# Expert stage of a two-block transformer kernel: blocks of 64 rows with both halves in one stationary tile, in place of 128 rows

## The diff under test

- A block has 64 rows. The gathered rows are turned into 64 columns; their high parts take columns 0 to 63 and their low parts columns 64 to 127 of one stationary tile `xgT`. Gate and up then need two matmuls for each of 8 chunks, against the high and against the low weights. Rows 0 to 63 of the result hold the high half's part and rows 64 to 127 the low half's.
- ScalarE copies both results out of PSUM. Eight small plain 32-bit matmuls against `fold` (two identities of 64 on top of each other) turn them and add the two halves. SiLU and product then act on the turned tiles of 128 x 256, and the hidden rows need no turn of their own.
- The down product has four chunks. The first two (`SPLIT_D`) remain three `float32r` matmuls with split weights; the last two are one plain 32-bit matmul each for every half of the columns, on the unsplit weights.
- The host stores each expert matrix in the order of the tiles, so a partition's share of a 1 MB load is one run of 8 KB in HBM, in place of four runs of 2 KB (gate, up) or two of 4 KB (down).
- The most further blocks rise from 8 to 16 (`OVB = OVER + 1`), run only if an expert has more than 64 rows; the routing arithmetic is adapted to 64.

```diff
-OVER = 7
+TB = 64
+OVER = 15
+SPLIT_D = 2
...
-                    src = {"G": w_gate, "U": w_up, "D": w_down}[w][e].rearrange("(k p) n -> p k n", p=P)
-                    n, lo = src.shape[1] // 2, LOADED[w] + 2048 * h
-                    sp.dma_start(arena[:, lo:lo + 2048].rearrange("p (k n) -> p k n", k=n), src[:, n * h:n * h + n, :]
-                                 ).then_inc(MS["w" + w][h], 16)
+                    src = {"G": w_gate, "U": w_up, "D": w_down}[w][e]
+                    lo = LOADED[w] + 2048 * h
+                    sp.dma_start(arena[:, lo:lo + 2048], src[:, 2048 * h:2048 * h + 2048]).then_inc(MS["w" + w][h], 16)
...
-                nc.scalar.activation(xgT[u % 2][0], PS[:, 0:2, :].rearrange("p c (a b) -> p (c a) b", b=P),
-                                     ACT.Identity).then_inc(MS["xea"], 1)
+                nc.scalar.activation(xgT[u % 2][:, :, 0:TB], turned[:, :, 0:TB], ACT.Identity).then_inc(MS["xea"], 1)
+
+            def copy_g(i, u):
+                act_e.wait_ge(MS["useG"], lin(i, u, 2, 2))
+                nc.scalar.activation(gsb, PS[:, 2, :], ACT.Identity).then_inc(MS["gc"], 1)
+
+            def copy_u(i, u):
+                act_e.wait_ge(MS["useU"], lin(i, u, 2, 2))
+                nc.scalar.activation(usb, PS[:, 3, :], ACT.Identity).then_inc(MS["uc"], 1)
 
             def silu(i, u):
-                act_e.wait_ge(MS["useG"], lin(i, u, 2, 2))
+                act_e.wait_ge(MS["gu"], lin(i, u, 1, 1))
                 act_e.wait_ge(MS["hm"], lin(i, u, 1, 0))
-                nc.scalar.activation(hsilu, PS[:, 2, :], ACT.Silu).then_inc(MS["sl"], 1)
+                nc.scalar.activation(sT, PS[:, 4, 0:4 * TB], ACT.Silu).then_inc(MS["sl"], 1)
+
+            def h_high(i, u):
+                act_e.wait_ge(MS["hm"], lin(i, u, 1, 1))
+                nc.scalar.activation(hTs[0][:, 0:SPLIT_D, :], hT[:, 0:SPLIT_D, :], ACT.Identity
                                      ).then_inc(MS["he"], 1)
...
             def moe_a(i, u, prev, next_):
                 xgt_a(i, u + 1)
                 if prev:
-                    ht_copy(i, u - 1)
-                highs("U", i, u)
+                    silu(i, u - 1)
+                highs("U", i, u, range(2))
                 if prev:
-                    highs("D", i, u - 1)
-                silu(i, u)
+                    h_high(i, u - 1)
+                highs("U", i, u, range(2, 4))
+                if prev:
+                    highs("D", i, u - 1, range(SPLIT_D))
+                copy_g(i, u)
                 if next_:
-                    highs("G", i, u + 1)
+                    highs("G", i, u + 1, range(2))
+                copy_u(i, u)
+                if next_:
+                    highs("G", i, u + 1, range(2, 4))
                 if prev:
                     y_a(i, u - 1)
...
-                        ins = mm3(PS[:, bank, :], [x[:, c, :] for x in xgT[u % 2]],
-                                  (high(w, k)[:, of], low(w, k)[:, of]),
-                                  start=(c == 0), stop=(c == 7))
+                        mm(PS[:, bank, :], xgT[u % 2][:, c, :], high(w, k)[:, of], start=(c == 0), stop=False)
+                        ins = mm(PS[:, bank, :], xgT[u % 2][:, c, :], low(w, k)[:, of], start=False, stop=(c == 7))
                     if k % 2:
                         ins.then_inc(MS["use" + w], 1)
 
-            def turn_h(i, u):
-                pe.wait_ge(MS["hm"], lin(i, u, 1, 1))
-                pe.wait_ge(MS["hl"], lin(i, u, 1, 0))
-                for c in range(4):
-                    ins = nc.tensor.transpose(PS[:, 4, c * P:c * P + P], hsb[u % 2][:, c * P:c * P + P], ident)
-                ins.then_inc(MS["ht"], 1)
+            def turn_gu(i, u):
+                pe.wait_ge(MS["uc"], lin(i, u, 1, 1))
+                pe.wait_ge(MS["hm"], lin(i, u, 1, 0))
+                for j, buf in enumerate((gsb, usb)):
+                    for c in range(4):
+                        ins = mm(PS[:, 4, (4 * j + c) * TB:(4 * j + c) * TB + TB], buf[:, c * P:c * P + P], fold,
+                                 start=True, stop=True)
+                ins.then_inc(MS["gu"], 1)
...
+                    if k < SPLIT_D:
+                        pe.wait_ge(MS["lowD"], lin(i, u, SPLIT_D, k + 1))
+                    else:
+                        pe.wait_ge(MS["wD"][k // 2], lin(i, u, 16, 16))
                     for j in range(2):
                         of = slice(T * j, T * j + T)
-                        ins = mm3(PS[:, 5 + j, :], [x[:, k, :] for x in hT[u % 2]],
-                                  (high("D", k)[:, of], low("D", k)[:, of]),
-                                  start=(k == 0), stop=(k == 3))
+                        out = PS[0:TB, 5 + j, :]
+                        if k < SPLIT_D:
+                            ins = mm3(out, [x[:, k, :] for x in hTs], (high("D", k)[:, of], low("D", k)[:, of]),
+                                      start=(k == 0), stop=False)
+                        else:
+                            ins = mm(out, hT[:, k, :], loaded("D", k)[:, of], start=(k == 0), stop=(k == 3))
...
+def expert_rows(w):
+
+    n = w.shape[1] // P
+    return np.ascontiguousarray(w.reshape(NEXP, n, P, -1).transpose(0, 2, 1, 3)).reshape(NEXP, P, 4096)
```

More of the change, by code:

```diff
@@ L227, in build @@
         ysb = (xflat[:, 2 * D:3 * D], xflat[:, 3 * D:4 * D])
-        xgT = [[xh[:, 4 * u + 2 * j:4 * u + 2 * j + 2, :].rearrange("p a b -> p (a b)").rearrange(
-            "p (a b) -> p a b", b=P) for j in range(2)] for u in range(2)]
-        hT = [[whi[:, u, T * j:T * j + T].rearrange("p (a b) -> p a b", b=P) for j in range(2)] for u in range(2)]
+        xgT = [xh[:, 2 * u:2 * u + 2, :].rearrange("p a b -> p (a b)").rearrange("p (a b) -> p a b", b=P)
+               for u in range(2)]
+        turned = PS[:, 0:2, :].rearrange("p c (a b) -> p (c a) b", b=P)
+        gsb, usb = xn[:, 4, :], xn[:, 5, :]
+        sT = xn[:, 6, 0:4 * TB]
+        hT = xn[:, 6, 4 * TB:8 * TB].rearrange("p (a b) -> p a b", b=TB)
+        hTs = [whi[:, 0, 4 * TB * j:4 * TB * j + 4 * TB].rearrange("p (a b) -> p a b", b=TB) for j in range(2)]
         ftmp = sb("ftmp", [P, 2, T])
@@ L292, in build @@
         idyi = sb("idyi", [P, 2], I32)
[L293 to L298, removed]
+        hidf = hid[:, :, :, :].rearrange("p a b c -> p (a b c)")
+        hid_i = hidf.bitcast(I32).unsqueeze(2)
+        tabx, taby = hid_i[0:TB, 0:NBLK, :], hid_i[0:TB, NBLK:2 * NBLK, :]
+        fold = hidf[:, 2 * NBLK:2 * NBLK + TB]
+        ovi = sb("ovi", [P, 24], I32)
+        Ab = hidf[:, 2 * NBLK + TB:2 * NBLK + 2 * TB].bitcast(BF16).rearrange("p (q e) -> p q e", e=NEXP)
+        sq2b = sq2[:, :, :].rearrange("p a b -> p (a b)").bitcast(BF16)
+        rankoh = sq2b[:, 0:8 * TB].rearrange("p (j s) -> p j s", s=TB)
+        blkoh = sq2b[:, 8 * TB:8 * TB + 24 * NBLK].rearrange("p (j c b) -> p j c b", c=3, b=NBLK)
         reach = ftmp[:, 0, 0:8 * (NBLK + 1)].rearrange("p (j b) -> p j b", b=NBLK + 1)
@@ L311, in build @@
             "go", "gx", "gy", "lgT", "lgs", "tr", "te", "hd", "lg", "rq", "rp", "A", "rk", "ro", "oh",
-            "tb", "ti", "xt", "xea", "xev", "sl", "hm", "ht", "he", "hl", "yea", "yev", "gf", "fa", "fs", "ff",
+            "tb", "ti", "xt", "xea", "xev", "gc", "uc", "gu", "sl", "hm", "he", "hl", "yea", "yev", "gf", "fa", "fs",
+            "ff",
             "useG", "useU", "useD", "highG", "highU", "highD", "lowG", "lowU", "lowD")}
@@ L341, in overflow @@
         def overflow(eng):
-            return eng.If(eng.value_load(ovi[0:1, 8:9], min_val=0, max_val=OVER) > 0)
+            return eng.If(eng.value_load(ovi[0:1, 16:17], min_val=0, max_val=OVER) > 0)
         def nth(name, l, n):
@@ L605, in gather @@
                 pool.sem_inc(MS["go"], 1)
-                nc.gpsimd.tensor_copy(idxi[:, u % 2:u % 2 + 1], tabx[:, i * 2 + u, :]).then_inc(MS["gx"], 1)
+                nc.gpsimd.tensor_copy(idxi[0:TB, u % 2:u % 2 + 1], tabx[:, i * 2 + u, :]).then_inc(MS["gx"], 1)
                 pool.wait_ge(MS["gx"], lin(i, u, 1, 1))
                 pool.sem_inc(MS["go"], 1)
-                pool.indirect_dma_start(xg[u % 2], None, hm_dram, bass.IndirectOffsetOnAxis(
-                    ap=idxi[:, u % 2:u % 2 + 1], axis=0), bounds_check=T - 1, oob_is_err=False
+                pool.indirect_dma_start(xg[u % 2][0:TB, :], None, hm_dram, bass.IndirectOffsetOnAxis(
+                    ap=idxi[0:TB, u % 2:u % 2 + 1], axis=0), bounds_check=T - 1, oob_is_err=False
                     ).then_inc(MS["xg"][u % 2], 16)
@@ L923, in _, with highs @@
             act_e.wait_ge(sems["h"], nth("h", DEPTH, 16))
-            def highs(w, i, u):
-                for k in range(4):
+            def highs(w, i, u, quarters=range(4)):
+                for k in quarters:
                     act_e.wait_ge(MS["w" + w][k // 2], lin(i, u, 16, 16))
@@ L984, in last_a @@
             def last_a(i):
-                ht_copy(i, 1)
-                highs("D", i, 1)
+                silu(i, 1)
```

(90 more changed lines are left out.)

11 lines of the change are left out of this document (3 added, 8 removed).

## The program it belongs to

```
def _routed_experts(t, expert_ids, gate_w, w_gate, w_up, w_down):
    ...
    xs = t_pad[row_tok].reshape(n_blocks, MOE_BLOCK, d)

    def expert_block(args):
        xb, e = args
        hb = jax.nn.silu(xb @ w_gate[e]) * (xb @ w_up[e])
        return hb @ w_down[e]

    ys = lax.map(expert_block, (xs, block_expert)).reshape(n_rows, d)
    out = jnp.zeros((n_tok + 1, d), t.dtype).at[row_tok].add(ys * row_w[:, None])
    return out[:n_tok]
```

## Baseline

| | |
|---|---|
| time, median of 3 (lowest to highest) | 3022.77 us (3019.64 to 3024.59) |
| the profiled execution, own time | 3024.13 us |
| its span | 3022.3 us |
| TensorE matmul busy | 2797.1 us (93%) |
| VectorE busy | 1511.4 us (50%) |
| ScalarE busy | 957.4 us (32%) |
| GpSimd busy | 1125.5 us (37%) |
| granted TensorE clock, mean | 0.948 |
| HBM read | 376.97 MB |

### One profiled run, no edit

The page is one execution under the profiler, slowest core; times in us unless marked ns, Lnnn a source line. Parts: engine busy times, 40 slices in busy tenths (PEclk is TensorE's granted clock), DMA queues, the critical chain, the costliest instruction groups (busy, mean ns, idle before and its releaser), DMA issues.

```text
span 3022.3 us, 37867 instructions
## 1 busy us (share of the span) xinstructions
PE 2797.1 (93%) x13002; PEld 2217.2 (73%) x13002; DVE 1511.4 (50%) x2054; ACT 957.4 (32%) x1468; POOL 1125.5 (37%) x768
## 2 busy tenths in 40 slices
PE   6989889999998988989999999999898699999995
PEld 4768766887867777768887787776676488888884
DVE  4772653001345844640003343025654599999996
ACT  4322321111023214311110121112102477777875
POOL 4652005665757710036666654530151011111110
PEclk9999899999999999999999999979996899999997
DMA  3212002332322111013333222310022299999995
GB/s 130 63 35 91 1 9 76 97 97 89 92 70 77 49 57 42 1 56 93 95 97 112 85 79 89 98 49 1 22 84 91 87 349 357 362 362 368 368 362 198
DMA packets 139717, 373.33 MB, mean 124 GB/s; under 512 B 15440, under 2 KB 15568, under 8 KB 139472
## 3 DMA queue, kind: packets, MB, share of 16 engines
q1 hardware_dynamic: 129232, 360.23, 35.2%
q0 software_dynamic: 9504, 8.42, 0.9%
q10 hardware_dynamic: 864, 3.15, 0.3%
HBM read 376.97 MB, written 20.97 MB: 132 GB/s over the span
## 4 chain that ended last, share of the span: by engine, by line
PE 84%; DVE 8%; issue 2%; POOL 2%; ACT 2%; DMA 1%; DVEq 0%; ACTq 0%; SPq 0%; POOLq 0%
PE PS L1740 19%; PE PS L1741 19%; PE PS L1742 19%; PE PS L2066 7%; PE PS L2091 4%; PE PS L1757 2%; PE PS L2082 2%; PE PS L2036 2%; PE PS L1854 2%; PE PS L1806 1%; PE PS L1760 1%; PE PS L2146 1%; POOL arena L576 1%; DVE xl L1021 1%; POOL arena L575 1%
## 5 line engine op out<-in xcount | busy, mean ns | idle before, releaser
L552 POOL TENSOR_SCALAR whi<-ring 128x1024 fp32r<-128x1024 f32 x260 | 290.9, 1119 | 1237.3 <-PE PS L1742 971.1
L555 POOL TENSOR_TENSOR wlo<-ring,whi 128x1024 fp32r<-128x1024 f32 x260 | 642.2, 2470 | 21.7
L1740 PE MATMUL PS<-xh,whi 128*128 128x512 f32 x1152 | 458.1, 398 | 15.1 <-POOL wlo L555 7.1
L1741 PE MATMUL PS<-xl,whi 128*128 128x512 f32 x1152 | 452.1, 392 | 0.0
L1742 PE MATMUL PS<-xh,wlo 128*128 128x512 f32 x1152 | 451.5, 392 | 0.0
L1503 DVE TENSOR_TENSOR arena_r<-arena,arena_r 128x1024 fp32r<-128x1024 f32 x256 | 297.6, 1220 | 11.3 <-ACT arena_r L929 11.0
L929 ACT ACTIVATE arena_r<-arena 128x1024 fp32r<-128x1024 f32 x256 | 253.3, 1055 | 68.5 <-DMA arena<-w_gate 68.1
L1740 PEld LDWEIGHTS PS<-xh,whi 128*128 128x128 f32 x1152 | 218.3, 190 | 65.6 <-issue 10.1
L1740 PE MATMUL PS<-xs,whi 128*128 128x512 f32 x560 | 237.1, 423 | 20.3 <-DVE xs L1029 11.5
L1741 PEld LDWEIGHTS PS<-xl,whi 128*128 128x128 f32 x1152 | 218.6, 190 | 47.2 <-issue 2.4
L1742 PEld LDWEIGHTS PS<-xh,wlo 128*128 128x128 f32 x1152 | 218.4, 190 | 46.2
(11 more groups left out here) (376 smaller groups left out, 5080.7 us busy)
## 6 DMA issues: line engine op xcount, KB each, us to landing
ring<-ring_w SPq DMA_DIRECT2D x280, 512.0 KB, 3.5
arena<-w_gate SPq DMA_DIRECT2D x64, 1024.0 KB, 7.6
arena<-w_up SPq DMA_DIRECT2D x64, 1024.0 KB, 7.7
arena<-w_down SPq DMA_DIRECT2D x64, 1024.0 KB
arena<-y_dram SPq DMA_DIRECT2D x8, 512.0 KB, 7.4
xT<-xT_in SPq DMA_DIRECT2D x1, 2048.0 KB, 8.5
out<-arena SPq DMA_DIRECT2D x4, 512.0 KB, 2.6
arena<-memT_in SPq DMA_DIRECT2D x1, 1024.0 KB, 7.5
```

The lines of the kernel that those rows point to most:

```text
L552: nc.gpsimd.tensor_scalar(whi[:, t % 2, :], ring[:, t % RING, :], 1.0, 0.0, ALU.mult, ALU.add).then_inc(sems["whi"], 1)
L555: nc.gpsimd.tensor_tensor(wlo[:, t % RING, :], ring[:, t % RING, :], whi[:, t % 2, :], ALU.subtract).then_inc(sems["split"], 1)
L1740: mm(out, a[0], b[0], start=start, stop=False)
L1741: mm(out, a[0], b[1], start=False, stop=False)
```

## A guess before measuring

The prediction took the DMA to bind at 16.2 us a block, with TensorE at 14.5 to 15.5: 31 blocks x 1.8 = 56 us off, about 5 given back, 3023 - 51 = 2972 us, 8 in 10 between 2938 and 3012.

## On the chip

New time over old: 0.9888, so faster.

| | before | after |
|---|---|---|
| time, median of 7 (lowest to highest) | 3021.85 us (3007.35 to 3024.59) | 2988.07 us (2968.26 to 2997.8) |
| profiled execution, own time | 3024.13 us | 2980.81 us |
| span of it | 3022.3 us | 2979.0 us |

The ratio after to before is 0.9888, with a 95% interval of 0.9856 to 0.9921: the changed kernel takes 34 us less. The interval reaches from 24 to 44 us.

The account below looks back on a forecast made before the run.

Parts of the forecast that it names:

- both TensorE's work and the DMA's stand at the same height, and the change lowers both: Expert stage: TensorE and DMA engines, both busy throughout at 18.0 us a block, were taken as two equal limits, both lowered.
- the DMA binds, 16.2 us a block: Expert stage after the change: longer packets raise 365 GB/s to 390 to 415, 15.7 to 16.5 us, above TensorE's 14.5 to 15.5.
- the plain and small matmuls: TensorE, per block: four plain 32-bit matmuls of down at 2.6 to 3.6 us, eight turns 0.9, eight folds about 0.9.
- pipelining lost: Down product on TensorE: plain 32-bit matmuls, 646 ns each before, might rise to perhaps 0.9 us each without overlap.
- The 5 us given back: Outside the steady blocks: wider routing tables, a longer last-block chain and first-block effects return about 5 of 56 us.
- The overflow stage: Further blocks for experts over 64 rows: expected skipped (largest transfer 51 rows); otherwise 16 more blocks of 16.2 us, near 3230 us.
- Or the new chain stalls TensorE: Expert stage, milder adverse case: copy, fold, SiLU, product, split hold up TensorE, giving 3012 us; no separate chance given.

## Review

### Why the prediction was right in direction and size, and what it had wrong

**The direction and the time.** The forecast was 2972 us with 2938 to 3012; the measured median is 2988.07 us. The reasoning "both TensorE's work and the DMA's stand at the same height, and the change lowers both" led to a gain of 51 us; 34 us came. The direction was right, but only one of the two was a limit. That the number fell into the range is in part luck: 16.2 us a block was worked out for the DMA, which was not the limit, and happened to lie near the 16.8 us of TensorE, whose own forecast of 14.5 to 15.5 us was too low.

**The main cause: TensorE's own instructions.** The kernel is 34 us faster because a block of the expert stage takes 16.8 us in place of 18.05, and TensorE's instruction stream sets both. Three runs show it. With the new 8 KB runs alone in the kernel before, the time was 0.9997 of it (0.9985 to 1.0008) and every block still took 18.05 us. With 0.92 of 6.29 MB a block not loaded in the changed kernel, the expert stage (from the third pair of `w_gate` loads to the first load of its results) took 517.7 us against 518.0. With 1.8 us of matmuls left out at the same loads, most of the blocks that ran freely took 14.9 to 15.2 us in place of 16.8. VectorE does not set the pace either: with all of down in split form it had two quarters of a matrix more to split, and the free blocks became shorter with TensorE's work, 16.0 us. In a block, 72 `float32r` matmuls became 44, which gives back 28 x 0.233 = 6.5 us, and four turns of the hidden rows gave 0.4; the four plain matmuls take 3.6 us of that and the eight folds 1.7. That leaves 1.6 us less work, of which some 0.3 us returned as small waits between instructions.

**The step that failed: "the DMA binds, 16.2 us a block".** The rows before, at 365 GB/s with a DMA share of 1.01, were read as a limit. They were the pace of the consumer: 8 KB runs alone changed neither the block nor the time. The same engines gave 389 to 394 GB/s once they were asked, 421 GB/s over 3 us in the kernel with a chunk of down less, and with the old 2 and 4 KB runs 385 GB/s over a whole block of 16.8 us and 407 GB/s over 3 us. The trace before had the sign of it too. Its rate in 40 slices of 3.55 us, from 2450 to 2592 us, is far from even and reaches 407:

```profile
GB/s 375 396 330 350 380 347 345 371 346 370 393 407 270 374 399 347 342 334 302 376 395 407 330 356 391 376 347 356 276 377 392 398 377 327 389 377 379 373 300 351
```

A share of 1.0 here says that transfers were always outstanding; it does not say that none could have gone faster. (6.5 MB at 365 GB/s is 17.8 us, where the forecast had 17.7, and at 390 GB/s 16.7 us, where it had 16.5; neither slip moves the 16.2.) The Trainium skill, DMA: Bandwidth & Descriptors, section Specifications, puts the fabric's ceiling at 435 GB/s and the limit of HBM for a core at about 358; the measured 389 to 421 GB/s go past the second and stay under the first.

**The term that was mis-sized: the plain and small matmuls.** TensorE's block was put at 14.5 to 15.5 us and is 16.46 us of work. The long ones (10.1 forecast, 10.25 measured) and the turns (0.9, 0.93) were right. The plain ones were given 2.6 to 3.6 us and take 3.58, the top of that range, though not by the "pipelining lost" that it was put down to; the folds were given 0.9 us and take 1.70. In both, one plain 32-bit matmul stands in the trace as two records; the forecast read a mean of 646 ns of one record as the time of one long matmul, and gave a fold the price of a turn, which is one record. The page before had the sign of it: 56 squares of ScalarE, each used by one matmul, fed 112 records of 512 columns at line 2036.

```profile
L665 ACT ACTIVATE sq<-xT 128x512 f32<-128x512 f32 x56 | 35.3, 633 | 517.0 <-DVE xT L1340 478.8
```

A block at 16.8 in place of 16.2 us is 0.6 x 31 = 19 us, near the 16 us between forecast and result.

**The 5 us given back.** Wider routing tables and a longer last block were to cost about 5 us. In the two profiles nothing was given back: from the first router operation on, the changed kernel is 39.3 us shorter, and 31 blocks at 1.25 us are 38.8. Between the medians it is 34 us, and where the other 5 lie is not known.

**The overflow stage.** "It stays skipped" held: gate and up show 512 records for each of their two lines, 32 blocks of 16, and none more. The largest row transfer found before the change, 0.21 MB or 51 rows, agreed with it.

**"Or the new chain stalls TensorE".** It does not in the changed kernel's profile: 16.46 of a block's 16.8 us are work. What stalls TensorE in its near relatives is another thing that the forecast did not see. GpSimd issues the scatter of one block and then the gather of the rows of a later one. The scatter's issue mostly takes 0.93 us. It took 7.45 us in ten blocks with a chunk of down left out and in four with the old short runs, and 14.4 us in six with all of down in split form. With a chunk of down left out and fewer bytes loaded, it took 9.7 us in three blocks, and 2.7 us with a copy of 6.25 us behind it in two. In each of these 25 blocks the gather leaves late and TensorE waits for the rows, up to 6.8, 2.8, 10.0 and 8.1 us in these four kernels. After a wait of 5.80 us its granted clock was 0.50 (1.2 GHz) for 7 us or more.

What makes an issue long is known only in part. All 25 began 0.44 to 0.46 us after VectorE had started its subtractions of two SBUF operands, where VectorE had come to them without a pause, and the issue or the copy behind it ended only with such a run. But beginning inside a run is not enough: 27 other issues began 0.04 to 0.45 us into one, took 1.6 to 2.0 us and ended 2.02 us after its start, while VectorE went on for another 5 us or so in most. That is 0.80 us after the end of the first subtraction (1.22 us), and the issues of 7.45 us and more ended 0.80 us after the end of the last one. Why GpSimd comes in after the first in one case and only after the last in another is not shown. One block of each kind in the kernel with a chunk of down left out, GpSimd and then VectorE:

```profile
2451.10 1.71 POOL L630 DMA_INDIRECT y_dram<-xT,idyi  x1 [0.88 <-POOL idyi L627]
...
2466.90 7.45 POOL L630 DMA_INDIRECT y_dram<-xT,idyi  x1 [0.88 <-POOL idyi L627]
...
2450.31 0.41 DVE L1703 TENSOR_TENSOR xraw<-xraw,PS 128x256 f32<-128x256 f32 x1
2450.79 2.36 DVE L1525 TENSOR_TENSOR arena_r<-arena,arena_r 128x1024 fp32r<-128x1024 f32 x2
...
2466.13 0.40 DVE L1703 TENSOR_TENSOR xraw<-xraw,PS 128x256 f32<-128x256 f32 x1
2466.46 2.35 DVE L1525 TENSOR_TENSOR arena_r<-arena,arena_r 128x1024 fp32r<-128x1024 f32 x2
```

Both runs of subtractions last 7.1 us. In the first block VectorE paused for 0.07 us in front of it, in the second it did not. The changed kernel, in the same order:

```profile
2464.88 0.93 POOL L630 DMA_INDIRECT y_dram<-xT,idyi  x1 [0.88 <-POOL idyi L627]
...
2734.23 1.78 POOL L630 DMA_INDIRECT y_dram<-xT,idyi  x1 [0.88 <-POOL idyi L627]
...
2464.25 0.42 DVE L1703 TENSOR_TENSOR xraw<-xraw,PS 128x256 f32<-128x256 f32 x1
2465.20 2.36 DVE L1525 TENSOR_TENSOR arena_r<-arena,arena_r 128x1024 fp32r<-128x1024 f32 x2 [0.53 <-ACT arena_r L938]
...
2733.46 0.40 DVE L1703 TENSOR_TENSOR xraw<-xraw,PS 128x256 f32<-128x256 f32 x1
2733.99 2.36 DVE L1525 TENSOR_TENSOR arena_r<-arena,arena_r 128x1024 fp32r<-128x1024 f32 x2
```

The first issue begins in VectorE's pause from 2464.67 to 2465.20, as VectorE waits for ScalarE's high part. The second begins 0.24 us into a run and takes 1.78 us. In each block of this profile VectorE pauses for at least 0.13 us in front of the run, and no issue of the scatter is longer than 1.98 us.

**What the plain half is worth.** By TensorE's count, computing half of down without a split is a loss of 0.8 us a block, and free blocks without it do take 16.0 us; yet the whole kernel without it took 3015.69 us, 0.9981 of before (0.9932 to 1.003). Its profile, of one of its longest executions, has six issues of the scatter of 14.4 us, each in a stretched block; the changed kernel, whose VectorE has two quarters of a matrix less to split and pauses in front of its runs, has none. That the plain half pays by these pauses is a reading of the profiles; no run tested it alone. Likewise the long runs in HBM: with the old ones put back the kernel took 3000.69 us, 0.9928 of before (0.9899 to 0.9956). Its profile has three stretched blocks, each with a scatter's issue of 7.45 us, and no slower free blocks. The intervals of that run and of the changed kernel overlap, so the share of the layout in the time is likely but not measured apart.

The Trainium skill, SBUF — State Buffer, section SBUF: two separate sides, says that a VectorE operation with two SBUF inputs and a GpSimd operation that reads SBUF exclude each other for the whole instruction. The 27 shorter issues agree, as they came in after one subtraction. The 25 long ones were kept out for back-to-back instructions, up to 14 us. That the lock and nothing else holds the issue was read from timelines and not tested by a run that moves the issue.

What the six executions of the changed kernel contain that were only timed is not known. They spread from 2968 to 2998 us. Part of such a spread lies ahead of the expert stage: the third load pair began at 2432 us in the profiled one and at 2444 us in the kernel with fewer bytes, whose stage was as long, and the kernel before spread from 2992 to 3027 us over 13 executions of one round.

### What to carry to other kernels

Two engines or queues that are both at 100% need not both be the limit: ask which one is paced by the other, by the rate that it reaches in its best stretches, or take bytes away and matmuls away, one at a time. Count records for each matmul in the trace before using a mean as its price; a plain 32-bit one of 512 columns costs 0.89 us here, nearly four `float32r` ones. Work that is dearer on the limiting engine can still pay where it takes work off another one: the plain half cost TensorE 0.8 us a block, and the kernel without it was slower. When GpSimd issues gathers beside a busy VectorE, look for GpSimd instructions of 7 us that take 0.9 elsewhere, and compare their ends with the end of VectorE's run.

### What the runs showed of the hardware

- One core's weight stream reached 389 to 394 GB/s over 100 us stretches with 8 KB runs, 421 GB/s over 3 us, and with 2 and 4 KB runs 385 GB/s over 17 us and 407 GB/s over 3 us.
- GpSimd's issue of an indirect DMA (0.93 us) and a copy of 64 integers (0.20 us) lasted up to 14.4 and 6.25 us beside unbroken VectorE subtractions of two SBUF operands, and ended 0.80 and 0.04 us after the end of that run. 27 issues that also began inside such a run took only 1.6 to 2.0 us and ended 0.80 us after its first subtraction.
- A plain 32-bit matmul is two records; those of 512 columns are 0.447 us apart, those of 64 columns about 0.11 us, as long as a turn of 128 columns, which is one record.
- After 5.80 us without work TensorE ran at a granted clock of 0.50 for 7 us or more after its return. In the kernel with the old short runs the clock was 0.50 after a wait of 2.8 us too.
